# Drawing the second tile's mixer behind the first feed's branch products in a one-core decoder-layer kernel

## The diff under test

One line is added. After mixer 0 has been placed and feed 0 has been given its base, the place for what follows is set behind feed 0's eighth branch product (and 12 places more).

```diff
             place += MIX_US * stretch
             if t == 0:
                 feed_at[0] = (max(place, early.end()) + 2.0, 0.95)
+                place = feed_at[0][0] + 0.95 * br_at(0, KT) + 12.0
         feed_at[1] = (max(place, feed_at[0][0] + feed_us(0) * feed_at[0][1]) + 4.0, 1.05)
```

## The computation

```python
xn = rmsnorm(x, norm_mix)
z = xn @ w_in                                   # q, k, v, gates of both mixers
o_a = rmsnorm(gla(q, k, v, log_a, state), gla_norm) * silu(gg)
o_b = window_attention(sq, sk, sv, sinks)
merged = sigmoid(gate_a) * (o_a @ w_branch_a) + sigmoid(gate_b) * (o_b @ w_branch_b)
h = x + merged @ w_out
xn = rmsnorm(h, norm_ffn)                       # the expert layer: 16 of 128 x 128 experts in each of 8 heads
q = xn @ w_q
s1, s2 = q[:, :, 0] @ keys1.T, q[:, :, 1] @ keys2.T
idx, gate = top 16 of the sums of the top 16 of s1 and of s2, softmax
h = h + sum over the picks of gate * gelu(xn . u[idx]) * v[idx]
y = rmsnorm(h, norm_final)
```

## Baseline

| | before |
|---|---|
| time, median of 3 runs | 4023.64 us (4011.57 to 4029.8) |
| profiled execution, its own time / its span | 4018.11 us / 4016.3 us |
| TensorE busy | 3037.2 us (76%) |
| VectorE busy | 2397.4 us (60%) |
| GpSimd busy | 2357.1 us (59%) |
| ScalarE busy | 763.5 us (19%) |
| bytes moved | 1450.46 MB, mean 361 GB/s |
| mean granted TensorE clock | 0.857 of full speed |

### Profiler output for the unedited kernel

The page is one execution under the profiler, slowest core; times in us unless marked ns, Lnnn a source line. Parts: engine busy times, 40 slices in busy tenths (PEclk is TensorE's granted clock), DMA queues, the critical chain, the costliest instruction groups (busy, mean ns, idle before and its releaser), DMA issues.

```text
span 4016.3 us, 40126 instructions
## 1 busy us (share of the span) xinstructions
PE 3037.2 (76%) x14004; PEld 1667.2 (42%) x14004; DVE 2397.4 (60%) x6205; ACT 763.5 (19%) x1700; POOL 2357.1 (59%) x2188
## 2 busy tenths in 40 slices
PE   8998678699676798789866667688956665665667
PEld 7887567577333455467623223335400000000111
DVE  3343877666688555576668576446566666665540
ACT  5463301433234101232213201001100000000000
POOL 0000345355577655566567667466677777777775
PEclk9999789899787899899977777789977777777899
DMA  4546699799999999999999999999999999999999
GB/s 147 199 153 215 207 383 370 292 412 414 376 374 345 391 410 371 364 388 413 413 382 356 356 382 389 346 402 413 401 409 409 409 406 404 409 407 371 399 409 350
DMA packets 451042, 1450.46 MB, mean 361 GB/s; under 512 B 51992, under 2 KB 134744, under 8 KB 430472
## 3 DMA queue, kind: packets, MB, share of 16 engines
q0 software_dynamic: 313344, 1140.99, 72.8%
q1 hardware_dynamic: 137496, 306.90, 20.9%
HBM read 1384.08 MB, written 64.82 MB: 361 GB/s over the span
## 4 chain that ended last, share of the span: by engine, by line
PE 30%; DMA 26%; POOL 23%; issue 10%; DVE 7%; ACT 3%; SPq 1%; POOLq 0%; ACTq 0%; DVEq 0%; PEldq 0%
DMA e_v_rows<-in_v,e_expT 18%; POOL e_v_rows L1946 12%; POOL e_u_rows L1936 11%; PE e_o_ps L2241 6%; PE O L1845 5%; PE X L1810 4%; DVE e_u_rows L2157 2%; PE X L1827 2%; PE e_o_ps L898 1%; PE X L898 1%; PE e_o_ps L900 1%; PE e_o_ps L899 1%; DMA f_obT<-ob_cols 1%; DMA n_st<-in_state 1%; DMA jb_w<-in_w_big 1%
## 5 line engine op out<-in xcount | busy, mean ns | idle before, releaser
L1936 POOL DMA_INDIRECT e_u_rows<-in_u,e_expert x1024 | 1134.1, 1108 | 1071.5 <-DVE e_expert L2086 413.2
L2241 PE MATMUL e_o_ps<-e_v_rows,e_zw 128*32 128x512 f32 x4352 | 1241.4, 761 | 577.8 <-DMA e_v_rows<-in_v,e_expT 564.8
L2157 DVE CUSTOM_DVE_ANT_0 e_u_rows<-e_u_rows,e_xn 128x1024 f32<-128x1024 f32 x1088 | 1325.8, 1219 | 541.5 <-DMA e_u_rows<-in_u,e_expert 416.9
L1946 POOL DMA_INDIRECT e_v_rows<-in_v,e_expT x1088 | 1158.7, 1065 | 550.8 <-issue 281.0
L2241 PEld LDWEIGHTS e_o_ps<-e_v_rows,e_zw 128*32 128x32 f32 x4352 | 206.8, 124 | 1484.2 <-DMA e_v_rows<-in_v,e_expT 1145.7
L852 DVE TENSOR_TENSOR jb_wl<-jb_w,jb_wh 128x512 fp32r<-128x512 f32 (+1 forms) x200 | 132.1, 689 | 184.2 <-ACT jb_wh L775 184.0
L1845 PE MATMUL O<-f_oaT,f_ring 128*128 128x384 f32 (+1 forms) x768 | 231.9, 456 | 0.7 <-issue 0.7
L1845 PEld LDWEIGHTS O<-f_oaT,f_ring 128*128 128x128 f32 x768 | 144.4, 193 | 77.8 <-issue 11.7
L775 ACT ACTIVATE jb_wh<-jb_w 128x512 fp32r<-128x512 f32 (+1 forms) x200 | 121.1, 629 | 159.3 <-PE X L900 66.3
L1810 PE MATMUL X<-f_oaT,f_ring 128*128 128x384 f32 (+1 forms) x384 | 121.9, 473 | 34.4 <-DMA f_ring<-in_w_feed 29.0
L1996 ACT ACTIVATE e_zw<-e_wT 128x32 f32<-128x32 f32 (+1 forms) x36 | 8.9, 250 | 699.6 <-PE e_o_ps L2241 699.4
(11 more groups left out here) (340 smaller groups left out, 4661.4 us busy)
## 6 DMA issues: line engine op xcount, KB each, us to landing
f_ring<-in_w_feed SPq DMA_DIRECT2D x60, 1024.0 KB
jb_w<-in_w_big SPq DMA_DIRECT2D x48, 1024.0 KB, 8.3
ja_w<-in_w_big SPq DMA_DIRECT2D x24, 1024.0 KB, 5.1
a_ring<-in_w_feed SPq DMA_DIRECT2D x20, 1024.0 KB
e_v_rows<-in_v,e_expT POOLq DMA_INDIRECT x1088, 9.4
e_u_rows<-in_u,e_expert POOLq DMA_INDIRECT x1024, 10.1
z_feat<-jb_stage SPq DMA_DIRECT2D x64, 192.0 KB, 7.3
e_sc<-scores SPq DMA_DIRECT2D x36, 256.0 KB, 7.0
```

The lines of the kernel that those rows point to most:

```text
L1936: pool.indirect_dma_start(u_ring[:, count % U_RING, :], None, u_dram, bass.IndirectOffsetOnAxis(ap=index, axis=0)).then_inc(u_got[count % ...
L1946: pool.indirect_dma_start(v_ring[:, count % V_RING, :], None, v_dram, bass.IndirectOffsetOnAxis(ap=expT[:, t % 2, n:n + 1], axis=0)).then_ ...
L2157: dve.tensor_tensor_reduce(u_ring[:, count % U_RING, :], u_ring[:, count % U_RING, :], xn[t % 2][:, :], 1.0, 0.0, ALU.mult, ALU.add, dots[ ...
L2241: last = pe.matmul(o_ps[32 * j:32 * (j + 1), cols], zw[:, part % 2, j, hot_col:hot_col + 32], v_ring[:, (first + j) % V_RING, cols], start ...
```

## Measured

New time over old: 1.0036, so close to no change.

Over 20 executions of each, the changed kernel has a median of 4030.39 us (4017.44 to 4053.16) and the kernel before one of 4018.72 us (4006.14 to 4032.89); the ratio is 1.0036, 95% interval 1.0023 to 1.0049, which is 14.5 us (9 to 20) on 4019. The change makes the kernel slower by a third of a per cent.

The account below looks back on a forecast made before the run. It took waits for scores, then full VectorE, then full DMA engines beside feed 1 as bounds up to feed 1's last scores. +31 - 16 = +15 us, less overlap +11, gave 4035 us, range 4005 to 4064.

Parts of the forecast that it names:

- The place where mixer 2 begins: Start of mixer 2 on VectorE: near 455 us, against 424.3 us before the change.
- the end of the first selections: First two selections of experts on VectorE: would end near 410 us, against 424.3 before.
- the first scores: Feed 0's first scores, stored at 398.8 us before: some 14 us earlier without mixer 1's products between the branch products.
- the 31 of the forecast: Loss at mixer 2: it starts 31 us later, with 45 us taken for mixer 1's rest behind the selections.
- the selections inside mixer 1: Selections at mixer 1's place 35 of 80 cut it, so over half of mixer 1 runs behind them.
- all 28.4 us of VectorE's waits for scores: Before the change, the first two selections wait for feed 0's scores, with VectorE idle for 28.4 us.
- the case that it gave for a faster kernel: The 28.4 us wait vanishes, mixer 1's rest fits gaps, feed 1 ends 22 us earlier: 4001 us; faster 0.18.
- the gain in feed 1: Feed 1 has 49 dots beside it instead of 61; 12 gathers fewer at 401 GB/s give back 16 us.
- an overlapping tail: Some overlap of mixer 1's tail lowers the summed loss from +15 to +11 us.
- +31 - 16 - 4: Forecast sum: mixer 2 31 us later, 16 us back in feed 1, 4 us for mixer 1's overlapping tail.
- the shift reaches the end undiminished: Behind feed 1's last scores the order is unchanged, so the +11 us there reaches the kernel's end whole.

## Looking back

### Why the prediction was right, and which of its terms was not

The predicted direction and size held: 4035 us was forecast (range 4005 to 4064) for a kernel of 4023.6, 11 us more, and 20 executions gave 4030.4 against 4018.7 us, ratio 1.0036, which is 14.5 us. That the two lie so close is partly luck: the sum had a loss and a gain that were both too large.

**The main cause: mixer 1 begins some 50 us later, and only part of that is given back.** TensorE gave mixer 1 its first turn with feed 0's first branch product before, and 49 us behind it after. Before, mixer 1 was then finished early and VectorE stood idle for 20.8 us until feed 0's first scores could be selected from. With a quarter of the change's shift mixer 1 started 13 us later, which filled that idle time (0.9 us left) and cost nothing that can be measured (ratio 1.0006, interval 0.9985 to 1.0026, mixer 2 not later). The change's 50 us are more than that. On VectorE mixer 2 stands behind mixer 1, whose last step now ends at 444.8 us, and its own first step comes 9 us later, at 454.0, with dots and a selection between them. So mixer 2 begins 25.2 us later, counted from the first branch product, feed 1's first merge, which waits for gates that are loaded behind mixer 2, 19.2 us later and feed 1's last scores 14.8 us later. Double the change's shift cost 39 us at those scores and a ratio of 1.0067. The shift of feed 1 and its dots by places alone, with the mixers left where they were, also costs 14.3 us at those scores, so the two do not add up; in the changed kernel VectorE was done with its dots 18 us ahead of the merge, and the late mixers are what counted.

**The place where mixer 2 begins was forecast well** (455 us; 454 measured), and so was the end of the first selections (410; 406), because the first scores indeed came earlier (398.8 to 377.8 us; 14 us were forecast, 21 measured). But 4.4 of these 454 us were there before anything that the change acts on, so the loss at mixer 2 is 25.2 us and not the 31 of the forecast. The reason given for it was only half right. The prediction blamed the selections inside mixer 1, which cut it in two. With selections and dots moved behind mixer 1, mixer 1 ran without a break, but its last step plus 17.1 us of selections still put mixer 2 only 4.7 us earlier, counted from the first branch product; the last scores came 10.9 instead of 14.8 us later than before, with 36 dots ahead of feed 1 as in the kernel before; ratio 1.0016 (0.9993 to 1.0039). By the marks the late start costs most and the cut adds a few microseconds; the times of that run are too close to both kernels to show it. One line was misread besides: the prediction put all 28.4 us of VectorE's waits for scores down to the first two selections, but 7.6 us of them stood before a later one, at 672 us. Its sum does not use the figure; the case that it gave for a faster kernel, 4001 us, does.

**The term that was mis-sized is the gain in feed 1.** The prediction took the DMA engines' share of 1.02 at 401 GB/s for the limit beside feed 1 and valued 12 gathers fewer at 16 us. The count was right (36 dots had begun before feed 1's first merge, 48 after), the value was not: from first merge to last scores feed 1 took 170.6 us before and 166.2 us after, 4.4 us less, and 167.2 us where only the dots were moved. TensorE sets the pace of the products there. The chain of waits of the kernel before shows feed 1's branch products 7.45 us from start to start, TensorE busy for 7.16 of them:

```profile
543.12 7.16 PE X L1810 x32
550.57 7.16 PE X L1810 x32
```

After the change, with 352 instead of 398 GB/s on the DMA engines over the same seven products, the chain has the same step:

```profile
566.72 7.16 PE X L1811 x32
574.17 7.16 PE X L1811 x32
```

Less DMA traffic did not speed up what keeps the same step at either rate. The queries kept their time too (70.6 us from the first query product to the stored scores before, 70.7 after); the whole gain lies between the branch products and the queries, where a load, the `w_out` products and VectorE's norm stand on the chain (47.0 us before, 42.5 after). The Trainium skill says on the page "Perfetto Trace Analysis", section "Identifying the Most-Contended Engine", that the occupancy of the DMA engines is misleading and that HBM utilization, their throughput against the memory's peak rate, should be used instead. Here their share fell from 1.02 to 0.95 over the branch products with no change in the time of these, which agrees with the first half; the rate of 401 GB/s alone would have misled as well.

**What made up for it was not in the sum at its size.** Between the beginning of mixer 2 and feed 1's first merge the kernel after is 6.0 us faster (104.7 against 110.7 us; 4 us were allowed for an overlapping tail). Feed 0's queries no longer run beside mixer 2, which is the likely reason, though no run tests it alone: with the selections moved behind mixer 1, too, no query stood beside mixer 2, and with 24 dots in it as before it took 67.1 us from its first to its last VectorE step instead of 75.5. Fewer dots are not the reason: mixer 2 had 26 in it after the change. So the sum that was forecast as +31 - 16 - 4 came out, counted from the first branch product, as +25.2 - 4.4 - 6.0 = +14.8 us.

**That the shift reaches the end undiminished** fits the times of this change, +14.8 us at feed 1 and +14.5 us (9 to 20) by the ratio of 20 executions, but it is not shown: in the pair of profiles the lag at the dots, counted from the first branch product, is 11 to 16 us up to feed 3 and -0.5 us at the last dot. For larger shifts it is not so clear either. A pure delay of 61 us on VectorE ahead of mixer 2 arrived as 62.7 us by the medians and as 48 us (37 to 58) by the ratio, and of the 39 us that the doubled shift cost at feed 1, 27 us (17 to 37) arrived. In all four profiles with feed 1 placed 52 places later or more, the lag shrank by 11 to 15 us at the start of feed 3; with a quarter of the shift and with the pure delay it did not (+3 and 0 us). In the former four the load with which feed 3 begins (36 us) is missing from the chain of waits, in the kernel before and the latter two it is there. Each is one execution; whether a late feed 1 is regularly given something back there stays open.

The page "Perfetto Trace Analysis" of the Trainium skill, section "Optimization Strategy", holds that interleaving stages with different limits may improve a kernel. This case agrees, and gives its price: mixer 1 took 84.3 us beside the branch products and 62.9 us where feed 0 was nearly finished (with double the change's shift), yet the kernel with the interleaved order is the faster one, by 27 us (17 to 37). That its 84 us lay beside work that had to be done anyway is the reading of these marks, not a measurement by itself.

### What to carry to other kernels

Before moving a stage on in-order engines, look for the wait that ends behind it: a shift is free as long as it fills that wait and costs beyond it. Here a start 13 us later used up a wait of 20.8 us and moved nothing behind it, and a start 50 us later moved the next mixer by 25 us. A stage beside others was slower here than nearly alone (84.3 us against 62.9), and that is no reason by itself to part them; count where the last of the chain ends. And before a lighter load is credited with time, check which engine keeps the step of the stage: a DMA share of 1.0 does not make the DMA engines the limit when TensorE is busy for 7.16 of every 7.45 us.

### What was not expected of the hardware

Nothing new showed in single instructions: a dot took 1.21 to 1.22 us and TensorE was busy for 7.16 us of a branch product step before and after the change. Not expected was the spread at one place: the lag against the profile of before changed at the start of feed 3 by -15 us (the change), -14 us (double shift and selections behind mixer 1), -11 us (only feed 1 shifted), +3 us (a quarter of the shift) and 0 us (pure delay) in single executions, though the order of work there is the same in all of them.
